# Order of the first units of a second attention block: ScalarE's bank reads and VectorE's side work moved

### Which function is being tuned?

```
h = _rms(x, norm1_g)
(a_q, a_k, a_v, i_q, i_k, i_w, b_q, b_kv, b_g, c_qkv, mix_g) = _split_last(h @ w_in, IN_SIZES)
a_q = _rms(a_q, qk[0]);  a_k = _rms(a_k, qk[1])
y_a = _dsa_attention(a_q, a_k, a_v, i_q, i_k, i_w, rel_a) @ w_branch_a   # top 64 keys by an index score
y_b = _nsa_attention(...) @ w_branch_b                                   # compressed, selected, window
y_c = _dilated_attention(_rms(c_q, qk[4]), _rms(c_k, qk[5]), c_v, rel_c) @ w_branch_c
g = sigmoid(mix_g)
x = x + (g[0] * y_a + g[1] * y_b + g[2] * y_c) @ w_out
# then a gated feed-forward layer
```

### What was edited?

On ScalarE, in unit 0, the two reads of input block 8 out of its banks stand ahead of the exponentials of unit 2 instead of behind them. On VectorE, the head sums and mean squares of block 7 and the scaling of branch C's keys (`dilated_normed`) move to the end of unit 1: the first two stood ahead of the units, the last at the end of unit 0. The roots of branch A that VectorE picks up from GpSimd move from unit 1 to unit 3, and each pair of `top_keys` steps comes one unit later.

```diff
                 if u == 0:
                     empties(nc.scalar.activation(pcT, ...), "cmpT")
+                if u == 0:
+                    for piece in DENSE_AT[0]:
+                        dense_out(piece)
                 if u + AHEAD < len(UNITS2):
                     exps2(u + AHEAD)
                 if u in LATE_FEATURES:
                     features(LATE_FEATURES[u])
-                for piece in DENSE_AT[u]:
+                for piece in DENSE_AT[u] if u else ():
                     dense_out(piece)
...
             compressed_probs()
-            wait_emptied(dve, ("z", 7, 0))
-            wait_emptied(dve, ("z", 7, 1))
-            head_sums(7)
-            mean_squares(7, 2)
             for piece in DENSE_FIRST:
                 next_low(piece)
             for u in range(len(UNITS2)):
...
-                if u == 0:
+                if u == 1:
+                    wait_emptied(dve, ("z", 7, 0))
+                    wait_emptied(dve, ("z", 7, 1))
+                    head_sums(7)
+                    mean_squares(7, 2)
                     dilated_normed()
-                if u == 1:
+                if u == 3:
                     inverse_root()
                     scaled_roots(SS_AQ, SS_AK)
...
-                for i in (2 * u - 2, 2 * u - 1):
+                for i in (2 * u - 4, 2 * u - 3):
                     if 0 <= i < TT * TOPK // 8:
                         top_keys(i)
```

### What did one profiled run look like?

How to read it: one execution, slowest core, us unless ns; L and a number is a source line. 1 busy time by engine, 2 the same in 40 slices (tenths; PEclk the granted TensorE clock), 3 DMA queues, 4 the chain that set the end, 5 groups by cost and what they waited for, 6 DMA issues and landing times.

```text
span 1112.0 us, 15860 instructions
## 1 busy us (share of the span) xinstructions
PE 1079.3 (97%) x6155; PEld 897.8 (81%) x6155; DVE 825.3 (74%) x1285; ACT 566.5 (51%) x874; POOL 114.2 (10%) x99
## 2 busy tenths in 40 slices
PE   4999999999999999999999999999999999999998
PEld 2785786888888888988888898877777788888887
DVE  2678789899999898988664777588664867676743
ACT  1475456564544434454443565757565445545532
POOL 0000000000000025000000002236554000000000
PEclk9998999999999999999999999999999999999999
DMA  9988872868979775867755466534333445656552
GB/s 340 358 295 188 314 266 98 321 203 283 324 266 335 271 263 191 296 226 253 246 189 190 129 206 196 166 99 149 114 115 114 152 155 162 189 186 188 187 196 102
DMA packets 145019, 236.83 MB, mean 213 GB/s; under 512 B 4901, under 2 KB 86322, under 8 KB 144690
## 3 DMA queue, kind: packets, MB, share of 16 engines
q1 hardware_dynamic: 138128, 221.12, 59.1%
q10 hardware_dynamic: 6818, 14.71, 4.4%
HBM read 229.26 MB, written 6.55 MB: 212 GB/s over the span
## 4 chain that ended last, share of the span: by engine, by line
PE 75%; DVE 12%; ACT 4%; DMA 4%; issue 3%; POOL 2%; ACTq 1%; SPq 0%; DVEq 0%; POOLq 0%
PE bank L701 72%; DVE ring_lo L1980 3%; DMA ring<-in_ffn_w_in 3%; PE bank L843 3%; DVE modacc L2109 1%; ACT w_hi L1532 1%; DVE small L2199 1%; ACT aux L1635 1%; POOL ring_lo L2949 1%; ACTq L1566 1%; DMA big<-in_ln_b 0%; DVE y_tok L2416 0%; POOL x_tok L2992 0%; DVE small L2318 0%; POOL x_tok L2985 0%
## 5 line engine op out<-in xcount | busy, mean ns | idle before, releaser
L1980 DVE TENSOR_TENSOR ring_lo<-ring,w_hi 128x1024 fp32r<-128x1024 f32 (+4 forms) x290 | 337.8, 1199 | 132.3 <-ACT w_hi L1532 132.0
L1532 ACT ACTIVATE w_hi<-ring 128x1024 fp32r<-128x1024 f32 (+3 forms) x312 | 314.1, 1039 | 239.2 <-PE bank L701 207.3
L701 PE MATMUL bank<-h,w_hi 128*128 128x512 f32 (+1 forms) x1152 | 276.9, 376 | 1.2 <-ACT tmp L1764 1.0
L701 PEld LDWEIGHTS bank<-h,w_hi 128*128 128x128 f32 x1152 | 191.9, 189 | 30.8 <-issue 3.0
L701 PE MATMUL bank<-w_hi,h 128*128 128x512 f32 (+4 forms) x640 | 192.1, 385 | 2.5 <-ACT big L1835 1.8
L701 PEld LDWEIGHTS bank<-h,ring_lo 128*128 128x128 f32 x1056 | 151.1, 190 | 15.0
L701 PE MATMUL bank<-h,ring_lo 128*128 128x256 f32 x1056 | 155.7, 282 | 0.0
L701 PEld LDWEIGHTS bank<-w_hi,h 128*128 128x128 f32 x640 | 119.7, 190 | 26.4 <-issue 4.4
L701 PE MATMUL bank<-ring_lo,h 128*128 128x512 f32 (+4 forms) x320 | 115.0, 381 | 0.0
L701 PE MATMUL bank<-w_hi,ff_hi 128*128 128x512 f32 x264 | 103.2, 391 | 0.0
L701 PE MATMUL bank<-ring_lo,ff_hi 128*128 128x512 f32 x264 | 102.7, 389 | 0.0
(11 more groups left out here) (277 smaller groups left out, 1345.8 us busy)
## 6 DMA issues: line engine op xcount, KB each, us to landing
aux<-in_w_mod SPq DMA_DIRECT2D x24, 2048.0 KB, 9.6
ring<-in_ffn_w_in SPq DMA_DIRECT2D x88, 512.0 KB, 5.2
ring<-in_w_in SPq DMA_DIRECT2D x24, 1024.0 KB, 5.0
ring<-in_ffn_w_out SPq DMA_DIRECT2D x22, 1024.0 KB, 5.2
ring<-in_w_ffn_in SPq DMA_DIRECT2D x44, 512.0 KB, 4.5
ring<-in_attn_w_qkv SPq DMA_DIRECT2D x12, 1024.0 KB, 14.5
ring<-in_w_ffn_out SPq DMA_DIRECT2D x11, 1024.0 KB, 5.0
bias_rows<-srow ACTq DMA_DIRECT2D x1, 5376.0 KB
```

The source lines that it names most:

```text
L701: return nc.tensor.matmul(o, l, r, start=start, stop=stop, **kw)
L1532: nc.scalar.activation(half_of(i, 0, half), raw_half(i, half), ACT.Copy).then_inc(w_hi, 1)
L1980: V.tensor_tensor(half_of(i, 1, half), raw_half(i, half), half_of(i, 0, half).bitcast(F32), ALU.subtract).then_inc(w_lo, 1)
```

### How fast was the old version?

| | before |
|---|---|
| time, median of 3 runs | 1114.47 us (1113.66 to 1114.65) |
| span of the profiled execution | 1112.0 us |
| TensorE matmul busy | 1079.3 us (97%) |
| VectorE busy | 825.3 us (74%) |
| ScalarE busy | 566.5 us (51%) |
| GpSimd busy | 114.2 us (10%) |
| mean granted TensorE clock | 0.995 |
| share of the chain that ended last | PE 75%, DVE 12%, ACT 4%, DMA 4% |

### Did it help?

Change in run time: +0.26%.

The changed kernel took 1116.45 us (median of 20 runs, 1113.75 to 1119.16), the kernel before 1114.43 us (median of 20, 1109.9 to 1119.29): ratio 1.0026, 95% interval 1.0017 to 1.0034. By the ratio that is 2.9 us slower (0.0026 x 1114.43; 1.9 to 3.8 us by the interval), while the two medians lie 2.02 us apart. No change was forecast, with 1115.5 us as the upper end of the range.

What follows compares the result with a forecast made beforehand. TensorE was taken to bound this stretch. At most 1.79 us removed, less a wait of some 1.7 us for GpSimd, left about 0.1 us net, so no change: 1114.3 us, range 1112.5 to 1115.5.

Steps and rivals of the forecast that it cites:

- The change removes at most 1.79 us: Ahead of block 9's first matmul: reads before exponentials free block 8's bank, removing at most TensorE's 1.79 us wait for ScalarE.
- Nearly all of it comes back at GpSimd: Fifteen microseconds later, at the first mix panel: roots start near 747.9, and TensorE waits some 1.7 us for GpSimd.
- at 4.36 us: GpSimd's roots, ahead of its first mix panel: they take 4.36 us, from near 747.9 to near 752.25.
- The net is 757.38 - 757.3, about 0.1 us: At the first mix panel: GpSimd's panel ends near 757.3, against TensorE's old arrival at 757.38, so about 0.1 us net.
- Slower needs GpSimd's panel to come over two microseconds later still: GpSimd's first mix panel: a slower kernel needs it over two microseconds later still, for which rows give no reason; chance 0.08.
- The strongest way to the other side: VectorE reaches squares over 1 us sooner, roots end before the panel's high part; 1.79 us stays, about 1112.2 us; faster 0.14.

### Why was the prediction wrong?

The main cause: VectorE's squares of block 7, moved to the end of unit 1, took GpSimd's roots with them. The roots stand ahead of the first mix panel in GpSimd's order, so the panel's low part came late, TensorE waited 4.16 us for it, and its granted clock was at about half for 4.8 us behind the wait. This is read in the stretch from ScalarE's copy of the compressed probabilities in unit 0 to TensorE's first matmul of the second mix panel, in one trace of each kernel: 29.42 us before, 32.46 in the changed kernel. With the squares put back and all else of the change kept, the panel's low part was ready 1.5 us before TensorE began the panel, and the stretch took 28.81 us. The whole kernel was then 1.0010 times before (0.9999 to 1.0022), against 1.0026 (1.0017 to 1.0034) for the change; that it is not under 1.0000, as the stretch would have it, is not explained.

- **"The change removes at most 1.79 us", TensorE's wait for block 8's bank: right as to the wait, too small by the clock.** Behind that wait the clock had been at half for 3.5 us, which cost another 1.49 us (4.53 against 3.04 us for the same pieces); both went. But with the early reads alone 2.47 us of it came back at block 9's bank, which ScalarE reads behind the exponentials of unit 4: the stretch was 0.83 us shorter than before, and the time 0.9996 of before (0.9981 to 1.0012). The prediction does not have this second wait; in the changed kernel the longer one for GpSimd covers it.
- **"Nearly all of it comes back at GpSimd": the right engine, and the roots start where it said.** They were put 10.96 us behind ScalarE's copy in unit 0 (747.89 - 736.93); measured 744.77 - 733.89 = 10.88 us.
- **GpSimd's four roots were priced "at 4.36 us", as before: they took 5.42.** At the new place the scaling of branch C's keys, 1.75 us on VectorE with two inputs in SBUF, started 0.17 us ahead of them, and the first root took 2.92 us of the 5.42. With the scaling alone put back into unit 0 they took 3.98 us. The page "SBUF — State Buffer" of the Trainium skill (section "Who interferes with whom") says that a VectorE instruction with two SBUF inputs contends with a GpSimd instruction that reads SBUF; the trace agrees, with 5.42 against 3.98 us.
- **"The net is 757.38 - 757.3, about 0.1 us", the panel's new start against its old: the step that failed.** It let a wait cost its length alone. Counted in the stretch, the panel started 0.88 us later than before (21.33 against 20.45) instead of 0.1 sooner, mostly for the longer roots; and the half clock behind the wait, a term that the sum did not have, added 2.16 us (11.13 against 8.97 us to the next panel). The wait itself was 4.16 us where 1.7 were forecast: TensorE came to it 1.49 us sooner, at full clock, and the panel about 1 us later. With 18 matmuls on a constant put into the wait the panel started at the same 21.33 us, the clock stayed at full, and it took 8.97 us to the next panel; the whole kernel was 1.0017 times before (1.0005 to 1.0028), which the timing does not tell apart from the change's 1.0026. 0.88 + 2.16 is the 3.04 us by which the stretch grew. The timed difference, 2.9 us by the ratio and 2.02 by the medians, is of that size; that one trace comes so near it is in part luck.
- **"Slower needs GpSimd's panel to come over two microseconds later still": wrong for the same reason.** About 1 us later than forecast was enough (21.33 us into the stretch, where 757.3 - 736.93 = 20.37 was forecast), once the clock fell behind a longer wait.
- **The strongest way to the other side, that the roots would be over early and the whole 1.79 us stay, was the opposite of what came.** And even where GpSimd was not the last, with the early reads alone or with the squares put back, the stretch gained under 1 us (0.83 and 0.61), by the read of block 9.
- **A rival cause that was half right: VectorE's end of unit 1 itself.** With three mix panels made ahead of the roots GpSimd's panel was ready 3.9 us sooner in the stretch, and the kernel was as slow (1.0027, 1.0014 to 1.0040): the panel ran beside VectorE, two of whose small instructions took 2.37 us instead of 0.33, and block 9's read ended 2.03 us later. So two chains end near the same place, and in that kernel mending GpSimd's order alone handed the wait to the other.

What stays open: how far the half clock behind a wait varies from one execution to the next (the figures come from one trace of each kernel, where a wait of 1.79 us was followed by it and waits of 2.47 and 2.69 us were not), why the time with the squares put back lies above what its stretch gives (a fall of the clock behind its wait of 2.69 us in other executions would act that way, but no trace shows one), and whether the early reads alone win their 0.83 us, which is under what these timings resolve.

### What carries over to other kernels?

Before moving a small piece of work "to where there is slack", follow what its result releases: here a reduction of 1.2 us moved on VectorE, and what hurt was four roots on GpSimd, in front of a panel that had 0.64 us to spare. Price a wait of the busiest engine with the clock behind it, as a range (here from nothing to 2.16 us on top of the wait), and ask for each wait that goes which one stands next: here the same kind of wait stood some fifteen microseconds on. When equal spans hide a difference, compare a stretch between two instructions that both kernels have.

### What did the runs show of the hardware that was not expected?

- Waits of a few microseconds changed TensorE's granted clock, but not each time: it was at half behind waits of 1.79, 2.72, 3.40 and 4.16 us, and stayed at full behind waits of 2.47 and 2.69 us. "TensorE: Matmul & The Clock Gate" of the Trainium skill ("What's actually happening") says that the throttled clock is the default and activity releases it; the rows agree, with 0.51 behind the wait of 4.16 us and 1.00 once the wait was filled with matmuls on a constant. It says too that the same kernel differs from run to run in how many of its first matmuls run slow; of first matmuls no run here shows it, but the same code, from 80 to 120 us, had a clock of 0.91 in the trace before and 1.00 in that of the changed kernel.
- GpSimd and VectorE held each other up in both directions: a root of GpSimd took 2.92 us beside VectorE's scaling of branch C's keys and 1.48 us with that scaling moved away, and a VectorE instruction on 24 columns took 1.27 us instead of 0.17 beside GpSimd's low parts.
